# First layer's experts: sixteen short lists in four units of four, on strips of 32 columns

**Profile.** How to read it: one execution, slowest core, us unless ns; L and a number is a source line. 1 busy time by engine, 2 the same in 40 slices (tenths; PEclk the granted TensorE clock), 3 DMA queues, 4 the chain that set the end, 5 groups by cost and what they waited for, 6 DMA issues and landing times.

```text
span 2165.1 us, 33945 instructions
## 1 busy us (share of the span) xinstructions
PE 2038.8 (94%) x13884; PEld 1106.2 (51%) x13884; DVE 688.0 (32%) x1571; ACT 472.2 (22%) x1097; POOL 250.2 (12%) x299
## 2 busy tenths in 40 slices
PE   6999998999998999999999998899998999999998
PEld 3444567985443444444444666579873333232332
DVE  2031277652561111111112441667352111111112
ACT  2112275432301111111111211554320000000001
POOL 0001021210111111111110000023010010000100
PEclk9999999999999999999999999999999999999999
DMA  9688520001099999999996510100049999999994
GB/s 392 226 308 268 176 33 2 4 4 63 39 364 421 424 425 422 411 419 416 418 414 263 205 58 27 52 2 4 7 192 410 376 416 373 390 393 384 412 395 200
DMA packets 137191, 552.60 MB, mean 255 GB/s; under 512 B 24926, under 2 KB 63531, under 8 KB 87243
## 3 DMA queue, kind: packets, MB, share of 16 engines
q1 hardware_dynamic: 111643, 496.24, 57.0%
q0 software_dynamic: 18048, 32.24, 4.5%
q10 hardware_dynamic: 7344, 21.90, 2.5%
HBM read 545.19 MB, written 32.39 MB: 267 GB/s over the span
## 4 chain that ended last, share of the span: by engine, by line
PE 76%; DMA 13%; DVE 6%; ACT 2%; SPq 2%; issue 2%; DVEq 0%; ACTq 0%; POOLq 0%
PE bank L902 70%; DMA ring<-in_moe_w_up 8%; PE bank L905 6%; DMA ring<-in_w_ada 2%; DMA arena<-in_moe_w_up 1%; DMA ring<-y_rows 1%; DVE arena L1609 1%; SPq L654 1%; ACT arena L2391 1%; DVE h_t L1609 1%; DVE arena L1612 0%; ACT L2391 0%; DVE ring L1609 0%; DVE arena L2190 0%; DVE arena L2188 0%
## 5 line engine op out<-in xcount | busy, mean ns | idle before, releaser
L902 PE MATMUL bank<-ring,arena 128*64 128x512 f32 (+5 forms) x2688 | 686.4, 506 | 33.2 <-DMA ring<-in_moe_w_up 22.6
L902 PE MATMUL bank<-arena 64*64 64x64 f32 (+8 forms) x5696 | 655.2, 319 | 25.5 <-DMA arena<-in_moe_w_up 6.6
L902 PEld LDWEIGHTS bank<-arena 64*64 64x64 f32 (+6 forms) x5696 | 325.9, 144 | 223.4 <-issue 198.5
L902 PEld LDWEIGHTS bank<-ring,arena 64*64 64x64 f32 (+4 forms) x2688 | 245.9, 142 | 314.5 <-issue 303.2
L2388 ACT ACTIVATE arena<-bank 128x256 f32<-128x256 f32 (+6 forms) x462 | 203.9, 453 | 708.8 <-PE bank L902 367.6
L1609 DVE TENSOR_TENSOR arena<-arena,bank 128x256 f32<-128x256 f32 (+2 forms) x110 | 46.7, 425 | 604.1 <-ACT arena L2391 583.3
L905 PEld LDWEIGHTS bank<-cst,arena 128*128 128x128 f32 (+2 forms) x1046 | 134.5, 173 | 125.0 <-issue 98.6
L902 PE MATMUL bank<-ring,h_t 128*128 128x384 f32 (+5 forms) x704 | 191.1, 428 | 0.0
L905 PE MATMUL bank<-cst,arena 128*128 128x128 f32 (+2 forms) x1046 | 159.7, 288 | 10.3 <-ACT arena L2388 3.9
L2391 ACT ACTIVATE arena<-bank 128x256 f32<-128x256 f32 (+2 forms) x88 | 34.8, 395 | 589.4 <-PE bank L902 589.3
L902 PEld LDWEIGHTS bank<-ring,h_t 128*128 128x128 f32 x704 | 117.0, 191 | 67.7 <-issue 8.0
(11 more groups left out here) (211 smaller groups left out, 1451.1 us busy)
## 6 DMA issues: line engine op xcount, KB each, us to landing
ring<-in_moe_w_gate SPq DMA_DIRECT2D x78, 1024.0 KB, 14.4
ring<-in_moe_w_up SPq DMA_DIRECT2D x78, 1024.0 KB, 18.4
ring<-in_moe_w_down SPq DMA_DIRECT2D x78, 1024.0 KB, 15.6
arena<-in_moe_w_gate SPq DMA_DIRECT2D x50, 1024.0 KB, 15.4
arena<-in_moe_w_up SPq DMA_DIRECT2D x50, 1024.0 KB, 18.9
arena<-in_moe_w_down SPq DMA_DIRECT2D x50, 1024.0 KB, 15.6
ring<-in_w_ada SPq DMA_DIRECT2D x52, 576.0 KB, 6.0
ring<-in_w_in SPq DMA_DIRECT2D x12, 1152.0 KB, 11.1
```

What stands on the lines that cost most here:

```text
L902: return pe.matmul(o, a, b, start=first, stop=last)
```

**Old kernel.**

| | before |
|---|---|
| median of 3 runs | 2163.13 us (2162.27 to 2164.6) |
| the profiled execution's own time | 2166.95 us |
| its span in the trace | 2165.1 us |
| TensorE busy | 2038.8 us (94%) |
| VectorE, ScalarE, GpSimd busy | 688.0, 472.2, 250.2 us |
| moved by DMA | 552.60 MB, mean 255 GB/s |
| chain that ended last: TensorE, DMA | 76%, 13% |
| gate, up or down weights of one expert, one transfer | 1024.0 KB |

**Computes.**

```python
def moe_ffn(x2, w_router, bias, w_gate, w_up, w_down, sw_gate, sw_up, sw_down):
    ...
    def body(y, blk):                       # D_MODEL = 1024, EXPERT_FF = 256
        t_idx, wb, e = blk
        xb = xpad[t_idx]
        hb = jax.nn.silu(xb @ w_gate[e]) * (xb @ w_up[e])
        yb = (hb @ w_down[e]).astype(f32) * wb[:, None]
        return y.at[t_idx].add(yb), None
    ...
```

**Patch.** The first layer's units become 24 of one expert, 12 of two and 4 of four (40 in all), in a given order. A unit of four has 32 rows for each expert, and its four products go to strips of 32 columns. The lists are laid out so that the first 32 entries of a list lie on the even columns of `LST`, in both layers.

```diff
-MIDDLE, LIGHT = 20, 40
+MIDDLE, LIGHT = (24, 20), (16, 40)
+FIRST_ORDER = 'PPPWWWWWWL' + 'PWWPWWPWWL' * 3
...
+def first_units():
+
+    n_pairs, n_light = MIDDLE[0] // 2, LIGHT[0] // 4
+    at = {'W': 0, 'P': FULL[0], 'L': FULL[0] + n_pairs}
+    first, n, each = {'W': 0, 'P': FULL[0], 'L': FULL[0] + MIDDLE[0]}, {'W': 1, 'P': n_pairs, 'L': n_light}, {'W': 1, 'P': 2, 'L': 4}
+    units, columns = [], []
+    for k, kind in enumerate(FIRST_ORDER):
+        j = FIRST_ORDER[:k].count(kind)
+        units.append(tuple(first[kind] + j + n[kind] * q for q in range(each[kind])))
+        columns.append(at[kind] + j)
+    assert sorted(r for unit in units for r in unit) == list(range(NE))
+    return units, columns
+
+
 def moe_units(l):
 
     if l == DEPTH - 1:
         return [ranks for _, units in SETS for ranks, _ in units]
-    n, full = (NE - FULL[l]) // 2, FULL[l]
-    whole = [(r,) for r in range(FIXED, full)]
-    pairs = [(full + j, full + n + j) for j in range(n)]
-    units, i = [(r,) for r in range(FIXED)] + pairs[:RING], 0
-    inner = pairs[RING:-2]
-    for j, pair in enumerate(inner):
-        upto = len(whole) * (j + 1) // len(inner)
-        units += [pair] + whole[i:upto]
-        i = upto
-    units += pairs[-2:]
-    return units
+    return first_units()[0]
...
-        def list_slots(l, r):
-
-            if latent(l):
-                at = 32 * (r // 4) + r % 4 if r < 8 else HALF + 32 * (r % 2) + (r - 8) // 2
-            else:
-                at = HALF * (r // 8) + 32 * (r % 2) + r % 8 // 2
+        def list_slots(r):
+
+            if r < 8:
+                at = 2 * (r % 4) + r // 4
+                return LST[:, at:at + 57:8]
+            at = HALF + 32 * (r % 2) + (r - 8) // 2
             return LST[:, at:at + 29:4]
...
+                full, middle, n_light = FULL[l], MIDDLE[l], LIGHT[l] // 4
+                n_pairs = middle // 2
+                for q in range(2):
+                    at = full + n_pairs * q
+                    mm(bank[0][HALF * q:HALF * q + HALF, P:P + n_pairs], LST[:, 0:HALF], PERM[:, at:at + n_pairs])
+                for q in range(4):
+                    at = full + middle + n_light * q
+                    mm(bank[0][32 * q:32 * q + 32, P + n_pairs:P + n_pairs + n_light], LST[:, 0:HALF:2], PERM[:, at:at + n_light])
...
                 def strips(unit):
 
-                    return [(slice(0, P), 0)] if len(unit) == 1 else [(slice(HALF * m, HALF * m + HALF), m) for m in range(2)]
+                    n = P // len(unit)
+                    return [(slice(n * m, n * m + n), m) for m in range(len(unit))]
...
-                if latent(l):
-                    dve.tensor_scalar(RANKC[:, 5:6], RANKC[:, 2:3], float(FULL[l] + MIDDLE), 32.0, ALU.is_ge, ALU.mult)
...
+                at_light = float(FULL[l] + MIDDLE[l])
+                dve.tensor_scalar(RANKC[:, 5:6], RANKC[:, 2:3], at_light, 32.0, ALU.is_ge, ALU.mult)
...
```

More of the change, by code:

```diff
@@ L31 @@
 FULL = (24, 4)
-MIDDLE, LIGHT = 20, 40
+MIDDLE, LIGHT = (24, 20), (16, 40)
+FIRST_ORDER = 'PPPWWWWWWL' + 'PWWPWWPWWL' * 3
 LAST_ORDER = 'LLPLPWLPLPLWPLPLPWPLPWPL'
 def moe_sets():
-    first, count, sets = {'W': 0, 'P': FULL[1], 'L': FULL[1] + MIDDLE}, {'W': 0, 'P': 0, 'L': 0}, []
+    first, count, sets = {'W': 0, 'P': FULL[1], 'L': FULL[1] + MIDDLE[1]}, {'W': 0, 'P': 0, 'L': 0}, []
     for kind in LAST_ORDER:
@@ L44, in moe_sets @@
         if kind == 'P':
-            sets.append((FULL[1] + j, [((r, r + MIDDLE // 2), [(0, 64), (64, P)])]))
+            sets.append((FULL[1] + j, [((r, r + MIDDLE[1] // 2), [(0, 64), (64, P)])]))
         if kind == 'L':
-            n = LIGHT // 4
-            sets.append((FULL[1] + MIDDLE // 2 + j, [((r + 2 * n * g, r + 2 * n * g + n), [(64 * g, 64 * g + 32), (64 * g + 32, 64 * g + 64)])
+            n = LIGHT[1] // 4
+            sets.append((FULL[1] + MIDDLE[1] // 2 + j, [((r + 2 * n * g, r + 2 * n * g + n), [(64 * g, 64 * g + 32), (64 * g + 32, 64 * g + 64)])
                                                      for g in range(2)]))
         count[kind] += 1
-    assert [count[k] for k in 'WPL'] == [FULL[1], MIDDLE // 2, LIGHT // 4]
+    assert [count[k] for k in 'WPL'] == [FULL[1], MIDDLE[1] // 2, LIGHT[1] // 4]
     return sets
@@ L75, in moe_units @@
         return [ranks for _, units in SETS for ranks, _ in units]
-    n, full = (NE - FULL[l]) // 2, FULL[l]
-    whole = [(r,) for r in range(FIXED, full)]
-    pairs = [(full + j, full + n + j) for j in range(n)]
-    units, i = [(r,) for r in range(FIXED)] + pairs[:RING], 0
-    inner = pairs[RING:-2]
-    for j, pair in enumerate(inner):
-        upto = len(whole) * (j + 1) // len(inner)
-        units += [pair] + whole[i:upto]
-        i = upto
-    units += pairs[-2:]
-    return units
+    return first_units()[0]
 def unit_column(l, u):
-    return moe_units(l)[u][0]
+    return first_units()[1][u]
 SLOTS = 5
@@ L530, in more_starts @@
             n = P * tiles(l)
-            if latent(l):
-                return [32, 32 + CAP]
-            return [min(q, n - CAP) for q in range(HALF, n, CAP)]
-        def list_slots(l, r):
-            if latent(l):
-                at = 32 * (r // 4) + r % 4 if r < 8 else HALF + 32 * (r % 2) + (r - 8) // 2
-            else:
-                at = HALF * (r // 8) + 32 * (r % 2) + r % 8 // 2
+            return list(range(0, P * tiles(l), CAP))
+        def list_slots(r):
[3 more added lines that the diff above has]
+            at = HALF + 32 * (r % 2) + (r - 8) // 2
             return LST[:, at:at + 29:4]
@@ L815, in moe_walk @@
             rows(0, 0)
[L816 to L819, removed]
+            for u in range(n + 1):
                 if u < n:
@@ L823, in moe_walk @@
                     rows(u + 1, (u + 1) % 2)
-                out(u - 1, (u - 1) % RING, 16 * ((u - 1) // RING))
+                if u >= 1:
+                    out(u - 1, (u - 1) % RING, 16 * ((u - 1) // RING))
                 if u < n:
@@ L2166, in _ @@
                                   ).then_inc(*done('DVE', 'rt.room', l))
-                if latent(l):
-                    dve.tensor_scalar(RANKC[:, 5:6], RANKC[:, 2:3], float(FULL[l] + MIDDLE), 32.0, ALU.is_ge, ALU.mult)
-                    dve.tensor_scalar(RANKC[:, 6:7], RANKC[:, 2:3], float(FULL[l] + MIDDLE), None, ALU.is_ge)
-                    dve.tensor_scalar(RANKC[:, 7:8], RANKC[:, 2:3], float(FULL[l]), None, ALU.is_ge).then_inc(*done('DVE', 'rt.kind', l))
-                    wait('DVE', 'rt.kind', l)
+                at_light = float(FULL[l] + MIDDLE[l])
+                dve.tensor_scalar(RANKC[:, 5:6], RANKC[:, 2:3], at_light, 32.0, ALU.is_ge, ALU.mult)
+                dve.tensor_scalar(RANKC[:, 6:7], RANKC[:, 2:3], at_light, None, ALU.is_ge)
+                dve.tensor_scalar(RANKC[:, 7:8], RANKC[:, 2:3], float(FULL[l]), None, ALU.is_ge).then_inc(*done('DVE', 'rt.kind', l))
+                wait('DVE', 'rt.kind', l)
                 wait('DVE', 'rt.room', l)
@@ L2174, in _ @@
                 wait('DVE', 'rt.over', l)
-                if latent(l):
-                    tt(RANKC[:, 4:5], RANKC[:, 4:5], RANKC[:, 5:6], ALU.add).then_inc(*done('DVE', 'rt.over2', l))
-                    wait('DVE', 'rt.over2', l)
+                tt(RANKC[:, 4:5], RANKC[:, 4:5], RANKC[:, 5:6], ALU.add).then_inc(*done('DVE', 'rt.over2', l))
+                wait('DVE', 'rt.over2', l)
                 dve.tensor_scalar(LEFT[0:NE], RANKC[:, 4:5], 0.0, None, ALU.max).then_inc(*done('DVE', 'rt.left', l))
@@ L2187, in list_round @@
                         wait('DVE', 'rt.drop', l, r - 1)
-                    dve.max(list_slots(l, r), VT[:, 0:n_tok]).then_inc(*done('DVE', 'rt.list', l, r))
+                    dve.max(list_slots(r), VT[:, 0:n_tok]).then_inc(*done('DVE', 'rt.list', l, r))
                     wait('DVE', 'rt.list', l, r)
-                    dve.match_replace(VT[:, 0:n_tok], list_slots(l, r), VT[:, 0:n_tok], 0.0).then_inc(*done('DVE', 'rt.drop', l, r))
-                full, n_lists = FULL[l], N_SETS - FULL[l] if latent(l) else (NE - FULL[l]) // 2
+                    dve.match_replace(VT[:, 0:n_tok], list_slots(r), VT[:, 0:n_tok], 0.0).then_inc(*done('DVE', 'rt.drop', l, r))
+                full, n_lists = FULL[l], MIDDLE[l] // 2 + LIGHT[l] // 4
                 def codes_of(columns, src, code, tok):
@@ L2309, in _ @@
                         dve.wait_ge(m_sem(l, 'more_dropped'), (n_tok - CAP) // 8)
-                        dve.memset(LST[:, n_tok:n_tok + 32], 0.0)
-                        dve.tensor_scalar(LST[:, 32:64], LST[:, 32:64], RANKC[:, 6:7], None, ALU.mult)
+                        dve.memset(LST[:, 0:HALF:2], 0.0)
+                        dve.tensor_scalar(LST[:, 1:HALF:2], LST[:, 1:HALF:2], RANKC[:, 6:7], None, ALU.mult)
                         dve.tensor_scalar(LST[:, 64:P], LST[:, 64:P], RANKC[:, 7:8], None, ALU.mult).then_inc(m_sem(l, 'more_dropped'), 1)
```

**Forecast.** Transfers were taken to set the first layer's expert stage: 2163 - 3 (shorter tail) + 27 (three breaks of about 9 us) = 2187 us, or 10 us more without full strip overlap; predicted 2186 us, between 2166 and 2204 us.

**Outcome.** The changed kernel takes 2208.35 us (median of 4 runs, 2206.01 to 2210.98) where the kernel before took 2163.86 us (4 runs): a ratio of 1.02, with a 95% interval from 1.0182 to 1.0217. That is 44.5 us slower; 23 us had been forecast, and the time lies above the range.

A forecast was written before the change was run, and what follows sets the result against it.

The forecast's parts named there:

- the transfers set the stage: First layer's expert stage: unchanged bytes need about 540 us at 417 to 424 GB/s, so transfers bound it.
- taking four units of about 12 us from TensorE would only turn into waiting: First layer's expert stage: four fewer units free about 47 us of TensorE work, which becomes waiting.
- a unit of four would make the transfers stop: Single load queue: a four holds four of five slots, giving holes behind three fours followed by a pair, 27 us.
- 9 us for a break: Behind each four that a pair follows: about 9 us without weight transfers, three times, 27 us.
- only one 1 MB transfer is left, 2.5 us, while up, turns and down take 7.1 + 1 + 3.7 = 11.8 us: Behind a four, once the pair's second up weights land: about 9 us without weight transfers.
- perhaps 3 us shorter: End of the first layer's expert stage: the last unit's tail shrinks by perhaps 3 us.
- Four strips side by side: Fours' products: four 32-column strips run side by side as two of 64 do, saving about 47 us of TensorE work.
- The reserve of 10 us: Fours' products: 10 us more on the forecast time if four strips do not fully overlap.
- TensorE as the true bound: Expert stage rival: transfers merely stretch; most of 47 us gained, near 2120 us; faster by over 0.2% had chance 0.07.

**Why the prediction was half right.**

**The mechanism was right.** The forecast said that the transfers set the stage, that taking four units of about 12 us from TensorE would only turn into waiting, and that a unit of four would make the transfers stop. That is what happened. The main cause of the 44.5 us is that behind each of the three fours that a pair follows, the single load queue waits for the four's down product, which stands behind the pair's up product: the pair's second down load needs a slot that this product sets free. The transfers fall to 0 GB/s for 10 us (762 to 772 us, at the first four), and the three breaks miss 16.5, 18.2 and 17.5 us, together 52 us. With only the four's down product put ahead of the next unit's up product, the kernel took 2167.4 us beside 2167.5 us for the kernel before on the same chip. With only a unit of one expert put behind each four, it took 2170.9 us.

**The term that was too small: 9 us for a break, where 16.5 to 18.2 were measured.** The step that failed was "only one 1 MB transfer is left, 2.5 us, while up, turns and down take 7.1 + 1 + 3.7 = 11.8 us". Three things came on top of its 11.8 - 2.5 = 9.3 us in the first break:

- The one transfer wasn't left over. It was issued at 747.2 us, 4 us behind the pair's second up weights, and was in flight with them. The changed kernel's windows of 2 us show the rate fall from 756 us on, before TensorE begins at 758.8 us (last column, GB/s; before it the DMA share and the granted clock). What still moved behind 758.8 us was worth 0.5 us at 425 GB/s, so the 2.5 us couldn't be taken off.

```profile
754.00:756.00 2.00, 0.00 (x0) 0.00 (x0) 0.00 (x0) 0.00 (x0) 0.00 (x0) 0.50 1.03 426
756.00:758.00 2.00, 0.00 (x0) 0.00 (x0) 0.00 (x0) 0.00 (x0) 0.00 (x0) 0.50 0.71 295
758.00:760.00 2.00, 1.20 (x4) 0.60 (x6) 0.00 (x0) 0.00 (x0) 0.00 (x0) 0.50 0.36 150
760.00:762.00 2.00, 2.00 (x6) 0.54 (x4) 0.00 (x0) 0.00 (x0) 0.00 (x0) 0.50 0.11 41
762.00:764.00 2.00, 2.00 (x10) 0.71 (x8) 0.00 (x0) 0.00 (x0) 0.00 (x0) 0.90 0.00 0
...
772.00:774.00 2.00, 0.76 (x6) 0.32 (x2) 0.69 (x1) 0.87 (x2) 0.23 (x1) 1.00 0.48 70
774.00:776.00 2.00, 0.00 (x0) 0.00 (x0) 0.00 (x0) 0.00 (x0) 1.70 (x2) 1.00 0.88 356
776.00:778.00 2.00, 0.00 (x0) 0.00 (x0) 0.00 (x0) 0.00 (x0) 0.09 (x1) 0.52 0.91 295
```

- The up product took 8.86 us and not 7.09. TensorE had been idle for 11.4 us, its granted clock had fallen to 0.50 (1.2 GHz), and it came back to 1.00 (2.4 GHz) only when the product was under way. That is 1.8 us. (Behind the other two fours TensorE had waited 8.6 and 8.0 us, and the product took 9.66 and 9.9 us.) With the wait filled by matmuls whose results nobody uses, the product took 7.09 us, and this break shrank by 1.7 us, but the kernel still took 2207.3 us (the kernel before on that chip: 2167.5 us).
- The stop has edges: the fall before TensorE begins misses 1.0 us, and after the queue is released at 772.4 us the rate is back only at 780 us (70, 356, 295 GB/s above), which misses 2.4 us. Less the 0.5 us that still moved, that is what is left: 16.5 - 9.3 - 2.5 - 1.8 = 2.9 us.

Three breaks at 17 us in place of 9 are 25 us more, and with them alone the forecast would have been about 2211 us.

**The sum of the stage.** From the first up product to the last down product the stage took 574.0 us, 39 us more than the 535.1 us before: 52 us of breaks, less 13 us. The bytes are the same (552.60 MB for the whole kernel, before and after). About 4 of the 13 us are that between the breaks the transfers ran at 424 GB/s (800 to 880, 940 to 1040 us), and before at 417 to 424, 419 on the average from 640 to 1130 us. About 8 are the end of the stage, where the forecast had a tail "perhaps 3 us shorter": in the last 30 us before the end of the last down product the transfers ran at 200 GB/s before and at 319 GB/s after (last column):

```profile
1129.46:1159.46 30.00, 28.92 (x125) 11.55 (x123) 3.61 (x6) 3.98 (x9) 2.99 (x3) 1.00 0.49 200
```

```profile
1171.40:1201.40 30.00, 27.14 (x146) 11.13 (x142) 3.61 (x6) 3.98 (x9) 2.99 (x3) 1.00 0.77 319
```

Read this way, that term was too small as well, and as it makes the time shorter it hid a part of the first error. The other 5 us of the difference lie outside the stage. It begins 3 us later in this trace, but in four variants of the changed kernel, on another chip, it begins anywhere from 625 to 634 us, so this isn't put down to the change. With the lists' new code alone, and pairs in place of the fours, the ratio to the kernel before was 1.0016, from 1.0 to 1.0033.

**Four strips side by side: right.** The reserve of 10 us for strips that don't overlap wasn't needed: the four's up product took 7.11 us with 64 matmul instructions. The Trainium skill, "TensorEngine Tiling (Array Packing)", section "Theoretical Speedup", gives a factor of up to four for a dimension of 32 or less; the trace agrees for these products, 7.11 us with 64 instructions against 7.03 us with 16 for one expert.

**The other side: TensorE as the true bound, 2120 us.** The forecast named as its rival that TensorE's time sets the stage, so that most of the 47 us of its work is gained. It fell. In the kernel with the four's down product ahead the breaks are nearly gone (8.6 us missing) and TensorE is busy 38.7 us less in the stage (481.9 against 520.6 us); yet it waits 47.4 us for weights, where before it waited 13.6, and the stage takes 533.2 us, 1.9 us less than before.

**What to carry to other kernels.**

Where one in-order queue feeds several slots, a larger unit of work is not only "the same bytes": ask which load waits for which product, and whether that product stands behind one that itself needs a later load of the queue. If it does, engine and transfers take turns, and the break lasts as long as the whole chain of products (here 13.6 us), at a lowered clock, with both edges of the transfers. And where the transfers already run at their rate from end to end, as here, less work for the engine buys next to nothing (38.7 us less of it, 1.9 us gained), but holes in the transfers are paid: here 52 us of them made the stage 39 us longer.

**What the runs showed of the hardware.**

A product on four strips of 32 columns, each with other weights, took the time of one on the full 128 columns (7.11 and 7.03 us), so in this kernel the up products of four short lists cost TensorE no more than that of one long list.

Between the breaks, from 780 to 880 and from 940 to 1040 us, the transfers ran at 419 to 428 GB/s in windows of 10 us. From 800 to 880 us they did so (424 GB/s) while TensorE was busy all the time, so TensorE's load shows no effect on them. The Trainium skill, "DMA: Bandwidth & Descriptors", section "Bandwidth", has 425 GB/s for a load of 16 MB issued from GpSimd; the trace agrees, with loads of 1 MB that SyncE issues, several in flight at a time.

The stop was a wait of SyncE, and the 16 DMA engines had nothing to do (DMA share 0.00 from 762 to 772 us). The same page of the Trainium skill says in "Anatomy of one DMA — SWDGE (gpsimd) path" that any wait for a semaphore is done by the issuing sequencer before the transfer goes out. The trace agrees for SyncE's queue: its row for the pair's two down loads is 25.48 us long, from 747.24 us on, and beside it the rate is 0 GB/s.
